# Recurrent mixer's input projection in seven half-size products, with weight sums made by accumulating transfers

**Profile.** How to read it: one execution, slowest core, us unless ns; L and a number is a source line. 1 busy time by engine, 2 the same in 40 slices (tenths; PEclk the granted TensorE clock), 3 DMA queues, 4 the chain that set the end, 5 groups by cost and what they waited for, 6 DMA issues and landing times.

```text
span 2390.2 us, 29652 instructions
## 1 busy us (share of the span) xinstructions
PE 2089.1 (87%) x12276; PEld 1436.0 (60%) x12276; DVE 1151.7 (48%) x2254; ACT 430.0 (18%) x886; POOL 3.7 (0%) x17
## 2 busy tenths in 40 slices
PE   7999999997666666666666699999999999999998
PEld 5787888872222222222222258878999558899953
DVE  5999897331000000011011028564877655587774
ACT  2232211220000000000000012351333014233311
POOL 0000000000000000000000000000000000000000
PEclk9999999998887778788788899999999999999999
DMA  8526545789999999999999996443554443444530
GB/s 296 192 77 218 170 141 210 261 342 428 427 428 428 428 429 429 428 429 429 429 429 427 428 407 225 168 148 122 181 173 159 179 147 117 183 160 168 177 141 18
DMA packets 149450, 643.75 MB, mean 269 GB/s; under 512 B 10405, under 2 KB 54990, under 8 KB 120926
## 3 DMA queue, kind: packets, MB, share of 16 engines
q1 hardware_dynamic: 148062, 636.76, 67.8%
q10 hardware_dynamic: 1280, 5.44, 0.6%
HBM read 641.10 MB, written 1.08 MB: 269 GB/s over the span
## 4 chain that ended last, share of the span: by engine, by line
PE 63%; DMA 31%; DVE 5%; issue 1%; ACT 0%; SPq 0%; DVEq 0%; ACTq 0%
DMA arena<-in_w_down_dram 19%; PE PS L1954 15%; PE PS L1300 13%; PE PS L1198 8%; PE PS L1998 8%; DMA arena<-in_w_up_dram 6%; DMA arena<-in_w_gate_dram 5%; PE PS L1662 3%; DVE arena L2121 2%; PE PS L1716 2%; PE PS L1920 2%; PE PS L1797 2%; PE PS L1534 1%; PE PS L1550 1%; PE PS L1654 1%; DMA arena<-in_w_ada_dram 1%
## 5 line engine op out<-in xcount | busy, mean ns | idle before, releaser
L1662 PE MATMUL PS<-arena,hT 128*32 128x512 f32 x2048 | 313.7, 755 | 155.6 <-DMA arena<-in_w_up_dram 119.1
L1662 PEld LDWEIGHTS PS<-arena,hT 128*32 128x32 f32 x2048 | 66.0, 127 | 380.7 <-DMA arena<-in_w_up_dram 193.8
L2124 DVE TENSOR_TENSOR arena<-arena 128x1024 f32<-128x1024 f32 (+2 forms) x283 | 232.2, 840 | 47.6 <-PE PS L1998 23.1
L1716 PE MATMUL PS<-arena,hT 128*32 128x512 f32 x1008 | 169.0, 805 | 93.6 <-DMA arena<-in_w_down_dram 86.4
L1300 PE MATMUL PS<-hT,arena 128*128 128x256 f32 (+1 forms) x1136 | 248.2, 380 | 0.0
L2121 DVE SCALAR_TENSOR_TENSOR arena<-arena 128x512 f32<-128x512 f32 (+2 forms) x514 | 246.4, 547 | 0.8
L2124 DVE TENSOR_TENSOR hT<-hT,PS 128x512 f32<-128x512 f32 x16 | 16.4, 1026 | 467.4 <-PE PS L1662 467.4
L1300 PEld LDWEIGHTS PS<-hT,arena 128*128 128x128 f32 (+1 forms) x1136 | 211.0, 189 | 32.0 <-issue 3.3
L1198 PE MATMUL PS<-arena 128*128 128x256 f32 (+1 forms) x864 | 188.2, 377 | 0.0
L1198 PEld LDWEIGHTS PS<-arena 128*128 128x128 f32 x864 | 160.4, 190 | 22.5 <-issue 1.7
L1954 PE MATMUL PS<-hT,arena 128*128 128x128 f32 x1408 | 164.9, 275 | 0.6 <-DVE hT L2124 0.6
(11 more groups left out here) (334 smaller groups left out, 2272.7 us busy)
## 6 DMA issues: line engine op xcount, KB each, us to landing
arena<-in_w_gate_dram SPq DMA_DIRECT2D x64, 2048.0 KB, 40.7
arena<-in_w_up_dram SPq DMA_DIRECT2D x64, 2048.0 KB, 40.7
arena<-in_w_down_dram SPq DMA_DIRECT2D x63, 2048.0 KB, 38.5
arena<-in_ffn_w_up_dram SPq DMA_DIRECT2D x32, 2048.0 KB, 8.2
arena<-in_w_in_dram SPq DMA_DIRECT2D x36, 1024.0 KB, 7.8
arena<-in_ffn_w_down_dram SPq DMA_DIRECT2D x16, 2048.0 KB, 7.9
arena<-in_w_ada_dram SPq DMA_DIRECT2D x12, 2048.0 KB, 12.0
arena<-in_ssd_w_in_dram SPq DMA_DIRECT2D x10, 2048.0 KB, 10.3
```

What stands on the lines that cost most here:

```text
L1662: mm = pe.matmul(PS[32 * f:32 * f + 32, 1 + half, :], xe[:, 32 * (2 * pi + k):32 * (2 * pi + k) + 32], w[:, k, 512 * f:512 * f + 512], sta ...
L1716: mm = pe.matmul(PS[32 * q:32 * q + 32, 4 + n, :], htr[:, P * q + 32 * pi:P * q + 32 * pi + 32], w[:, q, 512 * n:512 * n + 512], start=(pi ...
L2124: return dve.tensor_tensor(o, a, b, f)
```

**Starting point.**

| | us |
|---|---|
| three timed executions | 2390.47, 2391.72, 2392.61 |
| median | 2391.72 |
| span of the profiled execution | 2390.2 |
| TensorE busy in the profiled execution | 2089.1 (87%) |
| VectorE busy | 1151.7 (48%) |
| ScalarE busy | 430.0 (18%) |
| TensorE busy from 1960 to 2040 | 79.88 |
| VectorE busy from 1960 to 2040 | 48.66 |
| DMA, share of time from 1960 to 2040 | 0.28 |

**Reference program.**

```python
def rglru_mixer(u, w_in, b_in, conv_w, conv_b, w_gx, b_gx, w_ga, b_ga, lam, w_out, b_out):
    proj = u @ w_in + b_in                          # 1024 -> 2 x 1280
    ybr = jax.nn.gelu(proj[..., :LRU_WIDTH])
    xbr = causal_dwconv(proj[..., LRU_WIDTH:], conv_w, conv_b)
    xh = xbr.reshape(bsz, s, LRU_HEADS, LRU_BLOCK)  # 10 heads of 128
    gx = jax.nn.sigmoid(jnp.einsum('bshi,hij->bshj', xh, w_gx).reshape(bsz, s, LRU_WIDTH) + b_gx)
    ga = jax.nn.sigmoid(jnp.einsum('bshi,hij->bshj', xh, w_ga).reshape(bsz, s, LRU_WIDTH) + b_ga)
    log_a = LRU_C * ga * jax.nn.log_sigmoid(lam)
    a_t = jnp.exp(log_a)
    b_t = jnp.sqrt(-jnp.expm1(2.0 * log_a)) * gx * xbr
    _, h = lax.associative_scan(_linear_combine, (a_t, b_t), axis=1)
    return (h * ybr) @ w_out + b_out
```

**Modification.** Panels 1 to 4 become four groups. Each group's 1024 x 512 weights are cut into quarters, and so are the activations (by halves of the depth and of the tokens); seven products of a quarter with a quarter, or of sums of them, stand in place of eight. Four sums of weight quarters per group are made in DRAM by the GpSimd queue's transfers, copies and accumulating ones, in the first block, and loaded as one more 2 MB panel per group. Four sums of activations are made by VectorE when the norm is known. Partial results are kept by ScalarE's copies, and VectorE adds twelve parts. The convolutions, the gates and the work behind them are reordered around that.

```diff
-TAIL = [..., ("ffn0", 24), ("lru_in", 5), ("lru_g", 1), ("lru_out", 3), ("ffn1", 24)]
+TAIL = [..., ("ffn0", 24), ("lru_in", 2), ("lru_sum", 1), ("lru_in", 1), ("lru_sum", 1), ("lru_g", 1),
+        ("lru_in", 1), ("lru_sum", 1), ("lru_in", 1), ("lru_sum", 1), ("lru_out", 3), ("ffn1", 24)]
...
+            def l_copy(g, to, src):
+                pool.dma_start(l_sum_dram[g][:, to, :, :], src).then_inc(s["l_made"], 16)
+            def l_add(g, to, half, rows):
+                for k in (0, 2):
+                    pool.dma_start(l_sum_dram[g][:, to, k:k + 2, :], l_columns(g, half)[:, 4 * rows + k:4 * rows + k + 2, :],
+                                   accum_op=ALU.add).then_inc(s["l_made"], 16)
+            pool.wait_ge(s["far_ready"], 1)
...
+            for g in range(L_GROUPS):
+                l_copy(g, 0, l_columns(g, 0)[:, 0:4, :])
+                l_copy(g, 2, l_columns(g, 1)[:, 4:8, :])
+            pool.wait_ge(s["l_made"], 16 * 2 * L_GROUPS)
+            for g in range(L_GROUPS):
+                l_add(g, 0, 1, 0)
+                l_add(g, 2, 1, 0)
...
```

ScalarE, its new order:

```diff
+            l_p1(0)
+            l_u2(0)
+            l_u3(0)
+            l_p1(1)
+            l_c21(0)
+            gate_pair(0)
...
+            for h in range(NL):
+                decay(h)
+                if h == 1:
+                    l_p1(3)
+                if h == 3:
+                    l_c21(2)
+                if h == 6:
+                    l_u2(3)
             for h in range(NL):
                 act.wait_ge(s["lb_chain"], 2 * h + 2)
                 act.activation(lt[:, h, :], lt[:, h, :], ACT.Sqrt).then_inc(s["la_act"], 1)
+                if h == 1:
+                    l_u3(3)
+            l_c21(3)
...
```

TensorE, a product and the order of the products:

```diff
+            def l_product(bank, weights, acts, opens_bank, ready=None, gates_done=0):
+                for u in range(2):
+                    for k in range(4):
...
+                        mm = pe.matmul(PS[:, bank, P * u:P * u + P], weights[:, k, P * u:P * u + P], acts[:, k, :],
+                                       start=(opens_bank and u == 0 and k == 0), stop=(k == 3), skip_group_check=True)
...
+            def l_last(n):
+                pe.wait_ge(s["t_sums"], T_SUMS + 4)
+                pe.wait_ge(s["part_add"], 3 * N_SPLIT + 3 * n + 2)
+                l_product(2 + n % 2, l_weights(n, "b22"), s_sum[3], False
+                          ).then_inc(used, ST.incs["lru_in"][n + 1] + ST.incs["lru_sum"][n])
...
+                if n < L_GROUPS - 1:
+                    l_s1t1(n)
+                    if n:
+                        lru_gates((0, 6)[n - 1])
+                    l_s2t2(n)
+                    l_second(n)
+                    if n:
+                        lru_gates((2, 8)[n - 1])
+                    l_s3t3(n)
+                    l_first(n + 1)
+                    l_fourth(n)
+                    if n == 1:
+                        lru_gates(4)
+                else:
+                    l_s2t2(n)
+                    l_s1t1(n)
+                    l_s3t3(n)
+                    l_second(n)
+                    l_fourth(n)
+                l_last(n)
```

VectorE, its new order (the loop of scans follows):

```diff
+            l_acts()
+            raw_scale("mix_pre1", "lru_in", lambda n: pads[:, n, 3:3 + T], rstd[:, :])
+            for t in range(4):
+                l_conv(t)
+            dve.wait_ge(s["lcv_done"], 4)
+            l_part_11(0)
+            l_part_22(0)
+            l_part_12(0)
+            for t in range(4, 8):
+                l_conv(t)
...
+            for h in range(5):
+                decayed(h)
+            l_part_11(3)
+            for h in range(5, NL):
+                decayed(h)
+            l_part_22(3)
+            l_part_12(3)
...
             for h in range(NL):
```

More of the change, by code:

```diff
@@ L98 @@
 N_PANELS = 12 * N_EXP
-TAIL = [("ssd_x", 1), ("ssd_dt", 1), ("ssd_x", 5), ("ssd_z", 4), ("ssd_out", 4), ("ffn0", 24), ("lru_in", 5),
-        ("lru_g", 1), ("lru_out", 3), ("ffn1", 24)]
+TAIL = [("ssd_x", 1), ("ssd_dt", 1), ("ssd_x", 5), ("ssd_z", 4), ("ssd_out", 4), ("ffn0", 24), ("lru_in", 2), ("lru_sum", 1),
+        ("lru_in", 1), ("lru_sum", 1), ("lru_g", 1), ("lru_in", 1), ("lru_sum", 1), ("lru_in", 1), ("lru_sum", 1), ("lru_out", 3), ("ffn1", 24)]
 N_UP, N_DOWN, RING_UP = 16, 8, 4
@@ L105 @@
 CHAIN, T_SUMS = 4 * N_SPLIT, 4 + 4 * N_SPLIT
+L_CHAIN, L_PARTS, L_ACTS = 16, 12, 4
 TWO_LOADS = (("lru_g", 0), ("lru_in", 2))
-FIRST_GATES, N_Y_GELU = 9, 7
+L_GROUPS, L_EARLY_Y = 4, 6
 def early_stream():
@@ L175, in __init__ @@
         for name, n in TAIL:
-            for j in range(n):
+            for i in range(n):
+                j = len(self.pos.get(name, [])) if name in ("lru_in", "lru_sum") else i
                 if name in ("ffn0", "ffn1"):
@@ L212, in proj_done @@
     return sems["pj_ps"], sum(not x[3] for x in A_TILES[:t + 1])
-TILES = {"ssd_z": [4] * 4, "ssd_x": [1] + [4] * 5, "lru_in": [1] + [4] * 4}
+TILES = {"ssd_z": [4] * 4, "ssd_x": [1] + [4] * 5}
 def tile_done(sems, used, sem, phases, t):
@@ L282 @@
         "m_ev", "chain_ps", "chain_ev", "p2_ps", "part_add", "t_sums", "tap_one",
-        "conv_tmp", "conv_out", "gelu_done", "am_ready", "ly_ps",
-        "ly_ready", "lcv_done", "lg_gate_ps", "lsig",  "lam_ready",
+        "conv_tmp", "conv_out", "gelu_done", "am_ready",
+        "ly_ready", "lcv_done", "l_made",  "lg_gate_ps", "lsig",  "lam_ready",
         "la_act", "lb_chain",  "lh_ready", "out_first", "out_ev", "out_stored", "pads_zero",
@@ L439, in program @@
         hs = view(arena, S6 + 17408, KD, T)
+        l_kept = [view(arena, S6 + 19456 + T * i, 2, P) for i in range(4)]
         rfin, var = (arena[:, S6 + 19456 + T * i:S6 + 19712 + T * i] for i in range(2))
@@ L472, in program, with l_half, l_columns, l_tiles @@
         lru_ga = A["lru_w_ga_2"][0].rearrange("h i j -> i h j")
+        def l_half(j, half):
+            c = 512 * j + 256 * half + LRU_W
+            return c if c < 2 * LRU_W else c - 2 * LRU_W
+        def l_columns(g, half):
+            c = l_half(g + 1, half)
+            return lru_w_in[:, :, c:c + T]
+        def l_tiles(g, half):
+            m = 4 * (g + 1) + 2 * half
+            return pads[:, m % 4:m % 4 + 2, 3:3 + T] if m < NL else yb[:, m - NL:m - NL + 2, :]
+        def l_bias(m):
+            c = COL["lru_b_in_2"] + (NL + m if m < NL else m - NL)
+            return cols[:, c:c + 1]
         def pt_count(a):
@@ L647, in _ @@
                     load("lru_in", j, dst, lru_w_in[:, :, c:c + 512])
-            g = ST.slots["lru_g"][0]
-            load("lru_g", 0, slot(g, NL, P), lru_gx)
-            sp.dma_start(slot(g, NL, P, NL * P), lru_ga).then_inc(slot_in[g], 16)
+                if j:
+                    if j == 1:
+                        sp.wait_ge(s["l_made"], 16 * 12 * L_GROUPS)
+                    load("lru_sum", j - 1, at("lru_sum", j - 1, 16, T), l_sum_dram[j - 1].rearrange("p t k c -> p (t k) c"))
+                if j == 2:
+                    g = ST.slots["lru_g"][0]
+                    load("lru_g", 0, slot(g, NL, P), lru_gx)
+                    sp.dma_start(slot(g, NL, P, NL * P), lru_ga).then_inc(slot_in[g], 16)
             for j in range(3):
@@ L668, in _ @@
             pool.memset(wr[:, :, N_EXP:32], 0.0).then_inc(s["wr_ready"], 1)
+            def l_copy(g, to, src):
[12 more added lines that the diff above has]
+                l_add(g, 2, 1, 0)
+            pool.wait_ge(s["l_made"], 16 * 6 * L_GROUPS)
+            for g in range(L_GROUPS):
+                l_copy(g, 1, l_sum_dram[g][:, 0, :, :])
+            pool.wait_ge(s["l_made"], 16 * 7 * L_GROUPS)
+            for g in range(L_GROUPS):
+                l_add(g, 1, 1, 1)
+            pool.wait_ge(s["l_made"], 16 * 9 * L_GROUPS)
+            for g in range(L_GROUPS):
+                l_copy(g, 3, l_sum_dram[g][:, 1, :, :])
+            pool.wait_ge(s["l_made"], 16 * 10 * L_GROUPS)
+            for g in range(L_GROUPS):
+                l_add(g, 3, 0, 1)
             pool.wait_ge(s["y_acc"], 8 * N_EXP)
@@ L1062, in ffn_act @@
                     q, last = g + SPLIT_0, g == N_SPLIT - 1
-                    act.wait_ge(s["part_add"], 3 * N_SPLIT * layer + 3 * g - 2)
-                    act.wait_ge(s["chain_ev"], CHAIN * layer + 4 * g + 1)
+                    act.wait_ge(s["part_add"], (3 * N_SPLIT + L_PARTS) * layer + 3 * g - 2)
+                    act.wait_ge(s["chain_ev"], (CHAIN + L_CHAIN) * layer + 4 * g + 1)
                     tap_one(q - 1, (0, 1))
-                    act.wait_ge(s["part_add"], 3 * N_SPLIT * layer + 3 * g)
+                    act.wait_ge(s["part_add"], (3 * N_SPLIT + L_PARTS) * layer + 3 * g)
                     tap_one(q - 1, (2, 3))
@@ L1077, in ffn_act @@
                     chain_copy(4 * g + 5 - last, g, fpads[:, q % 2, 0:2, 2 + P:2 + T])
-                act.wait_ge(s["part_add"], 3 * N_SPLIT * (layer + 1))
-                act.wait_ge(s["chain_ev"], CHAIN * (layer + 1))
+                act.wait_ge(s["part_add"], (3 * N_SPLIT + L_PARTS) * layer + 3 * N_SPLIT)
```

(188 more changed lines are left out.)

15 lines of the change are left out of this document (6 added, 9 removed).

**After the run.** The edit cost 0.62% of the run time.

The changed kernel takes 2405.66 us (median of five executions, 2404.15 to 2408.85), against 2391.72 us: a ratio of 1.0062, with a 95% interval of 1.0051 to 1.0073. It is 13.9 us slower.

What follows compares the result with a forecast made beforehand. It took TensorE as binding, never idle up to the output projection: 5.2 us saved, waits of 3 to 4 and 2 to 4 us, then about 8 us idle; output projection some 10 us later, 2401 us, range 2394 to 2411.

Steps and rivals of the forecast that it cites:

- main term: Before the output projection: scans wait behind the last part sum, which needs the last product; about 8 us of TensorE idle.
- the sum: Whole forecast: 5.2 us saved, waits of 3 to 4 and 2 to 4 us, about 8 us idle; 2401 us.
- The saving of 5.2 us: Input projection's matmuls: seven half-size products of 1.79 us make 12.5 us a panel against 13.8; 5.2 us over four panels.
- Waits for the part results: Chain through three engines inside the projection: TensorE waits 3 to 4 us at the start, 2 to 4 in the last group.
- the start: Projection's start: activation sums precede the scaling, ScalarE frees the first partial result behind four bias passes; 3 to 4 us.
- the last group: Last of four groups: part sum waits for a late product, ten decay operations queue behind, ScalarE copies late; 2 to 4 us.
- The hand-over: Last product to output projection: six scan-and-product steps at 1.19 us and a gating product, about 8 us of TensorE idle.
- The transfers: Accumulating transfers in the first block: spare DMA time expected to absorb them, with a small risk of loss.
- the forecast had 1.8: End of the projection's last product: forecast near 2041 instead of 2039.2, after the saving and the waits.

**Why the prediction was right.**

It said 2401 us (2394 to 2411), slower; 2405.7 us were measured. The mechanism and its main term were right, and the sum was short by 4.7 us.

**The main cause.** VectorE's program order sets the scans of the recurrence behind the sum of the last part, and that sum needs TensorE's last product. The scans, which used to run while TensorE was still multiplying, now run while it waits: 8.05 us of idle time before the output projection, where there was none, and 1.9 us more for the projection's start at a granted clock of 0.50. Two runs show it from both sides. The old kernel with nothing but a wait added, so that the scans begin after the last product, lost 9.5 us, beside the 13.9 of the change. The changed kernel with the scans set ahead of that sum, and an earlier part sum moved behind the ten decay steps that it had cut in two, took 2400.1 us, 9.9 us above the kernel before timed beside it, and in its trace the path from the last gate to the output projection fell from 29.95 to 24.8 us. Added up from the traces, the 13.9 us are 2.9 by which the last gate comes later, 9.1 by which the path behind it is longer (5.15 of them this order, the other 3.95 below), and 1.9 for the projection's slow start.

**The saving of 5.2 us was computed rightly and was used up.** A half-size product takes 1.79 us as forecast: 48 records, three products, in 5.36 us. But what sets the start of the output projection is the path from the gates through ScalarE's decays and roots and VectorE's scans, 20.85 us long before. In the old order the last 48 full matmuls ran beside it (20.7 us) and both ended together. Ten of the 28 products, with 2.9 us of the saving, stand behind the last gate, beside a path that gets no shorter when TensorE ends sooner. The other 18 stand ahead of the last gate and save 2.4 us there, but the waits between them (3.1 us) and a lower clock behind one of these took more: the last gate ended 55.3 us after the start of panel 0 before and 58.2 us after the change. With the scans set ahead and ScalarE's first copy set early, both at once, it is 54.8 us, and the kernel still takes 2398.1 us, 7.9 above the kernel before timed beside it.

**Waits for the part results.** For the start 3 to 4 us were forecast; 0.42 + 2.68 = 3.1 us were measured. With ScalarE's first copy ahead of its bias passes the kernel took 2401.8 us, 11.7 us above the kernel before timed beside it instead of 13.9. For the last group 2 to 4 us were forecast, and 0.43 + 1.06 + 1.80 = 3.3 us came.

**The hand-over.** The forecast had six steps of scan and product at 1.19 us and a product, about 8 us; it was 8.05 us.

**The term that was missing: the clock.** The sum counted TensorE's waits and not what follows them. The granted clock, 1.00 from 1990 to 2046, was 0.50 behind the 8 us of waiting, which is 1.2 GHz of 2.4, and 64 records took 15.95 us in place of 14.05. With the wait filled with products that nobody reads, they took 14.08 us at 1.00. The Trainium skill's page "TensorE: Matmul & The Clock Gate" (What's actually happening) says that "the default state is throttled, and activity releases the throttle"; the trace agrees, with 0.50 behind the wait, then 0.84, then 1.00. In the profiled execution a further 1.6 us went the same way behind the wait of 2.68 us at the start (clock 0.75 and 0.60 over 5 us). That term does not come every time: of the four traces with this wait the clock fell behind it in two and stayed at 1.00 in two. Small restarts at each of five waits, about 0.2 us each (16 records in 2.02 to 2.05 us to the end of the last instead of 1.79 to the next), are most of the rest of what the sum lacked. So the last product ended 4.1 us later than before, counted from panel 0, where the forecast had 1.8.

**The transfers.** They were expected to be absorbed in the first block, and no cost of theirs shows: with none of them made the kernel took 2404.2 us, 14.1 us above the kernel before timed beside it, with a ratio of 1.0058 (1.0045 to 1.0072) beside 1.0062 (1.0051 to 1.0073). TensorE was busy 305 us of the 310 in which they ran, with and without them. Intervals of this width do not exclude a cost of a few us.

**What stays open.** With both reorderings the path from the last gate to the output projection is 24.8 us and not 20.85. Its trace shows where the 3.95 us lie. The first decay begins 3.77 us after the last gate instead of 2.25, with a copy of a partial result ahead of it. ScalarE's first root comes 10.91 us after the first decay instead of 10.48; three copies stand between in the old kernel as well. The first scan begins 2.90 us after the first root instead of 0.90. These last 2.0 us lie with VectorE, whose first step for the decays began 1.0 us after ScalarE's first decay before and begins 4.7 us after it here (at 2026.12). It stands behind the last part sum of the third group, for which VectorE waits for TensorE; the first line is of the kernel before, the other two are of the kernel with both reorderings:

```profile
2021.75 0.42 DVE L2124 TENSOR_TENSOR arena<-arena 128x256 f32<-128x256 f32 x1 [2.21 <-ACT arena L1164]
```

```profile
2024.87 0.42 DVE L2300 TENSOR_TENSOR arena<-arena,PS 128x256 f32<-128x256 f32 x1 [2.63 <-PE PS L2178]
2025.20 1.33 DVE L2300 TENSOR_TENSOR arena<-arena 128x256 f32<-128x256 f32 x3
```

Two more part sums stand between the decay steps and the first scan. So the order that made the main cause is there once more, one group earlier. No run moved these sums or took the copies away, so what each is worth is read from the trace and not shown by a run.

**What to carry to other kernels.**

Work saved on the busiest engine shortens a stretch only where it brings forward what the stretch's end waits for. Here that was the path behind the last gate: 2.9 us of the saving stood beside it, and the 2.4 us ahead of the gate went into new waits. When an engine's in-order program gets a new step that waits for another engine's last result, set everything that does not need that result ahead of it: nothing in the scans needed the part sum they stood behind. Look for the same pattern at every such step, not only at the last: the steps for the decays stood behind an earlier part sum in the same way. And do not count a wait of the matrix engine by its length alone: behind the waits of 4.99 to 8.05 us that were left unfilled, 64 records took 15.95 to 17.04 us instead of 14.05.

**What the runs showed of the hardware.**

Where TensorE waited before the output projection, its 64 records began slowly in every trace: 15.95 us behind a wait of 8.05, 16.10 and 17.04 behind 8.04, 16.82 behind 7.71, 16.24 and 16.92 behind 4.99, against 14.05 with no wait and 14.08 with the wait filled. So 3 us less waiting won nothing back of the 2 to 3 us. Behind the wait of some 2.7 us at the projection's start the time differed from one execution to the next with the same instructions there: 112 records took 14.37 us in the traces of the changed kernel and of the one with the filled wait, and 12.74 us in those of the kernels with the scans ahead and without the transfers.

The accumulating transfers, 256 KB from DRAM to DRAM, landed in 6.1 us (median); 48 transfers in all, copies included, moved 16.8 MB between 63 and 371 us and raised the DMA share from 0.48 to 0.75, with no measured cost.
